# A decoder layer on eight cores: the first loads chained differently, and the last tile cut into 384 and 128 tokens

### What is the reference?

```python
x = x + FFN_RES * swiglu(rmsnorm(x, ffn1_norm_g[l]), ffn1_w_gate[l], ffn1_w_up[l], ffn1_w_down[l])
h = rmsnorm(x, mix_norm_g[l])
...
x = x + (y @ w_out[l] + b_out[l])
x = x + FFN_RES * swiglu(rmsnorm(x, ffn2_norm_g[l]), ffn2_w_gate[l], ffn2_w_up[l], ffn2_w_down[l])
return rmsnorm(x, final_norm_g)
```

### What was edited?

The last 512 tokens are cut into 384 and 128 instead of 256 and 256. The steps of the last three norms get explicit places beside the `dn` steps, and the multiplications of tiles 2 and 3a go in four parts of two row blocks. In the first pass a1 is asked for once unit 0 (not 1) has landed and a2 once unit 3 (not 4) has; unit 1 waits for the second part of a0 instead of the third, and unit 3 for unit 1 instead of the second part of a1.

```diff
-        "a0": (0, 384), "a1": (384, 384), "a2": (768, 384), "3a": (1664, 256), "3b": (1920, 256)}
+        "a0": (0, 384), "a1": (384, 384), "a2": (768, 384), "3a": (1664, 384), "3b": (2048, 128)}
...
 def AP_ROWS(step):
 
+    if len(step) == 4:
+        return range(8 * step[2] // step[3], 8 * (step[2] + 1) // step[3])
     return range(8) if len(step) == 2 else range(4 * step[2], 4 * step[2] + 4)
...
     order += [("dn", 3, 1, dm, 2) for dm in range(8)]
-    order += woven([("dn", 3, 1, dm, "3a") for dm in range(8)], whole_norm(("nf", 2)))
-    tail = whole_norm(("nf", "3a"))
-    order += woven([("dn", 3, 1, dm, "3b") for dm in range(8)], tail)
-    order += flat(whole_norm(("nf", "3b")))
+
+    two, a, b = ("nf", 2), ("nf", "3a"), ("nf", "3b")
+    beside = {"3a": [[("sq", two, 0)], [("st", two, 0), ("sq", two, 1)], [("st", two, 1), ("rs", two)],
+                     [("sq", a, 0), ("sq", a, 1)],
+                     [("ap", two, 0, 4), ("st", a, 0), ("st", a, 1), ("sq", a, 2), ("sq", a, 3)],
+                     [("ap", two, 1, 4), ("st", a, 2), ("st", a, 3), ("sq", a, 4)],
+                     [("ap", two, 2, 4), ("st", a, 4), ("sq", a, 5)],
+                     [("ap", two, 3, 4), ("st", a, 5), ("sq", a, 6)]],
+              "3b": [[("st", a, 6), ("sq", a, 7)], [], [("st", a, 7), ("rs", a), ("sq", b, 0)],
+                     [("sq", b, 1)], [("st", b, 0), ("sq", b, 2), ("ap", a, 0, 4)],
+                     [("st", b, 1), ("sq", b, 3), ("ap", a, 1, 4)], [("st", b, 2), ("sq", b, 4)],
+                     [("st", b, 3), ("sq", b, 5)]]}
+    for t in ("3a", "3b"):
+        for dm in range(8):
+            order += beside[t][dm] + [("dn", 3, 1, dm, t)]
+    order += [("st", b, 4), ("sq", b, 6), ("st", b, 5), ("sq", b, 7), ("ap", a, 2, 4), ("st", b, 6), ("st", b, 7),
+              ("rs", b), ("ap", a, 3, 4), ("ap", b)]
...
-            sp.wait_ge(*LANDED_AT(("wu", 0, 1 if t == "a1" else 4)))
+            sp.wait_ge(*LANDED_AT(("wu", 0, 0 if t == "a1" else 3)))
...
-        gate = {0: (x_in["a0_0"], 32), 1: (x_in["a0_2"], 32), 2: (x_in["a0_3"], 32), 3: (x_in["a1_1"], 16),
+        gate = {0: (x_in["a0_0"], 32), 1: (x_in["a0_1"], 32), 2: (x_in["a0_3"], 32), 3: (wf_in[1], 16),
                 4: (x_in["a1_3"], 16), 5: (x_in["a2_1"], 16)}
```

### What does the profiler show before the change?

One profiled execution on the slowest core, in us unless ns is written; L12 is line 12 of the kernel. 1 busy time (PEld: TensorE's weight loads), 2 busy tenths in 40 slices (PEclk: granted clock), 3 DMA queues, 4 the chain that ended last, 5 costly groups with the idle time before them and its releaser, 6 DMA issues.

```text
span 1266.1 us, 17854 instructions; the slowest of 8 cores (1259.9 to 1266.1 us)
## 1 busy us (share of the span) xinstructions
PE 1205.0 (95%) x6474; PEld 594.1 (47%) x6474; DVE 522.5 (41%) x915; ACT 409.3 (32%) x553; POOL 189.4 (15%) x220
## 2 busy tenths in 40 slices
PE   6999999999999799999899999899998999999996
PEld 4466666654444344444344444344443444444445
DVE  3422332244346623375643365443755421241145
ACT  3311011224265222455323555215454122202203
POOL 0010000000011511014300124301143000000000
PEclk9999999999999899999999999999999999999998
DMA  8398343423464325644354643356444444464454
GB/s 176 80 175 181 57 68 67 86 48 59 73 110 80 63 48 86 115 75 71 66 88 79 106 80 68 56 101 117 68 73 70 72 68 69 86 136 70 83 117 133
DMA packets 37220, 111.55 MB, mean 88 GB/s; under 512 B 4112, under 2 KB 10768, under 8 KB 37136
## 3 DMA queue, kind: packets, MB, share of 16 engines
q0 software_dynamic: 24080, 92.65, 43.7%
q1 hardware_dynamic: 11824, 17.21, 4.6%
q10 hardware_dynamic: 1232, 0.56, 0.2%
HBM read 194.65 MB, written 8.39 MB: 160 GB/s over the span
## 4 chain that ended last, share of the span: by engine, by line
PE 81%; DMA 5%; DVE 5%; ACT 4%; issue 3%; POOL 1%; ACTq 0%; DVEq 0%; SPq 0%; POOLq 0%
PE psf L607 22%; PE psf L583 22%; PE psf L587 21%; PE psm L788 4%; DMA wm_sb<-win 3%; PE psm L699 2%; PE psm L722 2%; PE psm L635 2%; PE psm L711 1%; DVE x_sb L955 1%; DMA wf_sb<-wdn 1%; DVE pc_sb L1062 1%; PE psm L686 1%; DMA yr_sb<-xT 1%; ACT L847 1%
## 5 line engine op out<-in xcount | busy, mean ns | idle before, releaser
L583 PE MATMUL psf<-h_sb,wf_sb 128*128 128x512 bf16 (+1 forms) x1488 | 330.2, 365 | 0.0
L587 PE MATMUL psf<-h_sb,wf_sb 128*128 128x512 bf16 (+1 forms) x1488 | 328.5, 364 | 0.0
L607 PE MATMUL psf<-a_sb,wf_sb 128*128 128x512 bf16 (+2 forms) x1606 | 319.6, 357 | 2.3 <-DVE x_sb L985 1.2
L976 DVE TENSOR_TENSOR a_sb<-silu_sb,psf 128x512 bf16<-128x512 bf16 (+1 forms) x198 | 127.3, 643 | 409.9 <-PE psf L587 334.6
L857 ACT ACTIVATE silu_sb<-psf 128x512 bf16<-128x512 f32 (+1 forms) x198 | 111.1, 561 | 379.5 <-PE psf L583 372.4
L607 PEld LDWEIGHTS psf<-a_sb,wf_sb 128*128 128x128 bf16 x1606 | 156.9, 99 | 153.6 <-issue 13.9
L587 PEld LDWEIGHTS psf<-h_sb,wf_sb 128*128 128x128 bf16 x1488 | 145.6, 98 | 152.6
L583 PEld LDWEIGHTS psf<-h_sb,wf_sb 128*128 128x128 bf16 x1488 | 142.5, 98 | 149.8 <-issue 8.5
L985 DVE SCALAR_TENSOR_TENSOR x_sb<-psf,x_sb 128x512 f32<-128x512 f32 (+1 forms) x152 | 91.0, 604 | 166.4 <-PE psf L607 166.4
L478 POOL DMA_DIRECT2D wf_sb<-wup x85 | 45.8, 539 | 520.7 <-PE psf L587 314.0
L857 ACT ACT_TABLE_LOAD x39 | 50.0, 1283 | 116.7 <-PE psf L583 110.5
(11 more groups left out here) (96 smaller groups left out, 802.6 us busy)
## 6 DMA issues: line engine op xcount, KB each, us to landing
wf_sb<-wup POOLq DMA_DIRECT2D x85, 512.0 KB, 5.2
wf_sb<-wdn POOLq DMA_DIRECT2D x31, 704.0 KB, 6.9
wm_sb<-win POOLq DMA_DIRECT2D x28, 512.0 KB, 7.2
wm_sb<-wout POOLq DMA_DIRECT2D x16, 512.0 KB, 6.0
outT<-x_sb SPq DMA_DIRECT2D x24, 256.0 KB, 5.5
x_sb<-xT SPq DMA_DIRECT2D x2, 2048.0 KB, 14.4
x_sb<-xT SPq DMA_DIRECT2D x8, 384.0 KB, 5.5
outT<-x_sb SPq DMA_DIRECT2D x16, 128.0 KB, 1.9
```

What stands on the lines that cost most here:

```text
L583: m = pe.h.matmul(pg[:, 0:n], w[:, 0, d, :], h_sb[:, d, c0:c0 + n], start=d == 0, stop=d == 7)
L587: m = pe.h.matmul(pu[:, 0:n], w[:, 1, d, :], h_sb[:, d, c0:c0 + n], start=d == 0, stop=d == 7)
L607: m = pe.h.matmul(po[:, 0:n], w[:, l, k * 128:(k + 1) * 128], a_sb[:, l, c0:c0 + n], start=l == 0, stop=l == 10)
L976: dve.h.tensor_tensor(a_sb[:, lf % 11, c0:c0 + n], silu_sb[:, g % 2, 0:n], BANK["up", g][:, 0:n], ALU.mult).then_inc(d_a, 1)
```

### How fast was the old version?

| what | value |
|---|---|
| median of 3 runs | 1267.77 us |
| the profiled execution's own time | 1267.68 us |
| its span (slowest core, core 3) | 1266.1 us |
| spans of the other cores | 1259.9 to 1264.7 us |
| TensorE matmul busy | 1205.0 us (95%) |
| VectorE busy | 522.5 us (41%) |
| ScalarE busy | 409.3 us (32%) |
| GpSimd busy | 189.4 us (15%) |
| mean granted TensorE clock, core 3 | 0.983 |

### What was expected?

The prediction took start and end to be bound by chains of loads and small norm steps, not TensorE's throughput; 2.5 us at the start plus 2.4 at the end made 4.9, giving 1262.8 us, range 1259.6 to 1266.2.

### Faster or slower?

The edit hardly moved the run time (-0.31%).

The changed kernel takes 1264.3 us (median of 7 runs) against 1267.9 us; the ratio is 0.9969 with a 95% interval of 0.9957 to 0.9981, so 3.9 us less (2.4 to 5.5). One run of the kernel before at 1469.7 us fell into a disturbed state of the chip and is left out of the ratio.

A forecast was written before the change was run, and what follows sets the result against it.

The forecast's parts named there:

- The tail: After the last product: one update, four multiplications of 384 tokens, eight of 128, 4.8 us instead of 9.2; 2.4 us gained net.
- the products of 128 tokens: In the last tile, 88 products at 0.065 us each, not half of 0.109, were to add 0.9 us.
- queued stores: At the kernel's end, the eight short stores would probably queue for another 1.1 us.
- The start: In the first loads, asking sooner for a1 and unit 3 would end a1's first group about 3 us sooner, 2.5 counted.
- near 25 to 27 us, despite some contention: In the first loads, when weight unit 3 should land, instead of 30.9 us; a0's fourth group then starts near 28.7.
- hardly move: At the start, the norm of a1 was to stay, its eight multiplications beginning at 31.58 us and taking 4.32 us.
- sharing the DMA engines: At the start, the first units share the engines with a1, so of about 3 us only 2.5 were counted.
- full pace in that group: In a0's fourth group, TensorE stood 2.22 us, then ran sixteen products at half pace, 5 us instead of the usual 2.6.
- Between start and end nothing was to change: Everything between start and end is untouched and follows TensorE, so time won at the start should stay won.

### Why was the prediction right, and where one term was not?

The forecast was 1262.8 us from a sum of 2.5 us at the start and 2.4 us at the end; measured were 1264.3 us, 3.6 us less than the 1267.9 of the same runs by the medians (3.9 by the ratio). The main cause of the gain is the tail: from the first product of tile 3a to the end of the span every core takes 32.7 to 33.0 us instead of 35.2 to 35.7, 2.5 us less in the mean. With the new order and cut of the tail alone that stretch took 32.87 us, and with the new first loads alone 35.35, as before (35.36).

**The tail, forecast 2.4 us, measured 2.5.** The step was: after the last product follow one update, four multiplications of 384 tokens and eight of 128, 4.8 us instead of 9.2, less 0.9 for the products of 128 tokens and less 1.1 for queued stores. Measured were 4.61 us (9.07 before, mean of the cores), 1.16 us more of products, and 0.77 us more of stores. The mechanism is the forecast one, four multiplications of 3a instead of eight behind the last update, and shorter ones of 3b. In the kernel before, VectorE did all eight of 3a, then the last update of 3b, waited 2.26 us for the last norm with nothing left to do, and did eight more. After, the update goes first, and four multiplications of 3a fill the time in which the norm of 3b is computed: on core 7 it was ready at 1257.12 us, before VectorE had finished them, so VectorE didn't stand at all. That the two sums agree to 0.1 us is in part luck, since one price was too low by 0.26 us and another too high by 0.33.

One of these prices was also put down to the wrong thing. The products of 128 tokens run at 0.63 us per eleven, 0.057 us each against half of the 0.109 of 256, which for 88 of them is 0.2 us and not 0.9. The 1.16 us by which the products' stretch grew has three parts (core 7 after against core 3 before): TensorE stands 1.9 us in five places (0.42 and 0.46 us of it for squares from ScalarE) where it stood 1.3 in one, 0.5 more; the eight sums of squares of 3a cost 0.163 us each instead of 0.109, 0.4 more; and four sums of 3b now come ahead of the last product, 0.2 more.

That this needed both parts of the tail was not forecast. With the new order but 256 and 256 tokens the stretch took 34.38 us, a gain of only 1.0, because TensorE ran ahead of ScalarE's squares; with 384 and 128 tokens in the old order it took 37.94 us, 2.6 more than before, because on VectorE the last update of 3b stood behind eight multiplications of 3a.

**The start, forecast 2.5 us, measured 0.7.** This is the step that failed. The forecast had unit 3 land "near 25 to 27 us, despite some contention", the fourth group of a0, which uses it, start near 28.7, and the norm of tile a1 "hardly move". Asked for at 18.8 us on average, unit 3 took 9.1 to 11.6 us on the eight cores to land, where it had taken some 6 before, so it was there near 28.6 us. The fourth group still started only at 31.04 (31.95 before), because tile a1 was now waited for: the last of the four quarters in which it is loaded came 2.3 us later (30.32 against 28.03 by the request that waits for it). With it the norm of a1 moved too: its multiplications began at 33.89 us instead of 31.75 and ended at 38.22, and a1's second group started 0.46 to 0.48 us after their end on every core, at 38.69 in the mean. Had the norm stayed, the group would have started near 36.5 us (an estimate, from 36.07 and 0.47), 2.8 us sooner than before, as forecast; the norm that was to stay is what took the gain away.

The forecast counted 0.5 us for sharing the DMA engines; they had much less time to give. From 2 to 32 us their busy share is 0.89 before and 0.89 after. With a1 and a2 alone asked for sooner, by 4.2 us for a1's first quarter, its last came 0.3 us sooner; with units 1 and 3 alone asked for sooner it came 2.2 us later; both of these and the full change start a1's second group within 0.25 us of each other (38.46 to 38.70 against 39.35). So the order of the requests decides who waits, and all that must land came only 1.9 us sooner: of unit 3 and a1's last quarter, the later landed at 31.7 us before and at 29.8 after.

One may ask whether the engines or the memory behind them, which all eight cores read at the same time, are the limit. The packets of the weight loads (4096 bytes) took 0.43 us in the mean from 2 to 32 us before, and 0.39 from 130 to 160 us, where the share is 0.33. So crowding made a packet longer by about a tenth, which points to the engines' own time as the limit. By these packets a unit of 512 KB, 128 of them, holds all sixteen engines for 3.4 us (an estimate); a1's last quarter came 2.2 to 2.3 us later behind it. A load made smaller was not tried.

The Trainium skill, in "DMA: Bandwidth & Descriptors", section "Issuing engines are not separate DMA queues", says that loads started by different engines run on the same 16 DMA engines and interleave, and that starting them on several engines saves only the time to start them. The trace agrees: a1 is asked for by SyncE and unit 3 by GpSimd, and the one delays the other (with unit 3 asked for 7.0 us sooner and the tiles as before, a1's last quarter came 2.2 us later).

The other half of the hoped gain, full pace in that group, came only in part, and it decided nothing here. TensorE still stood before the group (2.87 us on core 7, where its first eight products took 2.76 us, at half pace as before). On two of the eight cores the group ran at full pace, after waits of 1.03 to 1.07 us in the sums of a1 before it, and on three at a pace between; there too a1's second group had to wait for a1's norm.

**Between start and end nothing was to change.** That holds for the program, but one execution scatters there by as much as the change is worth. In the profile after, tile 2's last down projection took 21.72 us instead of 19.87, after waits of up to 2.61 us for a late weight unit. A kernel whose program up to that point is that of before showed 21.67 us and waits up to 3.14 us, so such a stage also comes without the change. That load runs beside the output stores of tile 1 and took 8.9 to 10.5 us before and 9.7 to 11.3 after; why it varies stays open. The two stages of the change give 3.2 us together (2.5 and 0.7), inside the measured 2.4 to 5.5; by the time of the whole kernel the tail alone gave a ratio of 0.9983 (0.9959 to 1.0007) and the start alone 0.9990 (0.9980 to 0.9999). What is left between 3.2 and 3.9 us is within the interval and isn't explained further.

### What carries over to other kernels?

Asking for loads sooner gains time only if the DMA engines have time to give: look at their busy share over the stretch first, and at how long the other loads in it take; at 0.89 the next wait was only for another load. Ask too what the load that gets delayed feeds: here it was the norm on which the next group depends. At the end of a kernel, leave work of the tile before for the engine that will have to wait for the last norm, and cut the last tile short only together with an order that lets its update go first: alone the cut cost 2.6 us and the order gained 1.0, and both together gained 2.5. Judge such parts by stage and over all cores, where the tail's sum varied by 0.3 to 0.5 us; whole spans varied by 6 to 7.

### What did the runs show of the hardware that was not expected?

- Half pace after a wait comes in two outcomes. With the tiles alone asked for sooner, three cores waited 0.44 to 0.89 us before a0's fourth group, kept a granted clock of 1.00 (2.4 GHz) and started a1's second group at 36.07 to 36.35 us; five waited 2.5 to 3.2 us, had a mean granted clock of 0.70 to 0.85 in the ten microseconds from 32 us, part of it at 1.2 GHz, and started it at 38.55 to 40.46 us. So waits longer by 1.6 to 2.7 us went with a start later by 2.2 to 4.4 us.
- Products of 128 columns with a new weight block each ran at 0.057 us, although a weight load is recorded with 0.099 us on that line: the loads overlap each other or the products.
- Packets of weight loads took nearly the same time whether the DMA engines were busy or not (0.43 us at a share of 0.89, 0.39 at 0.33, kernel before, mean of the cores), although all eight cores were loading.
- The same weight load was late by 0 to 3.1 us, by core and execution, in the stage of tile 2's last down projection (19.0 to 24.0 us, over all kernels here).
